# Page numbers loaded unchecked, state copies moved between the prompt's heads, value pages in a ring of six groups

### What does this kernel compute?

```python
past = cache_kv[page_table, :, c].reshape(Bd, past_len, N_KV, HEAD_DIM)   # pages of each sequence, c = 0..3
...
first = jnp.einsum('bnsgd,sdh->bngh', ch, w1[:CMP_STRIDE])                # compression of the cached rows
second = jnp.einsum('bnsgd,sdh->bngh', ch, w1[CMP_STRIDE:])
z = first[:, :-1] + second[:, 1:] + (b1 + jnp.einsum('sd,sdh->h', pe, w1))
return jax.nn.gelu(z) @ w2 + b2
...
o = (gates[0] * o_c + gates[1] * o_s + gates[2] * o_w).astype(h.dtype)    # compressed, selected, window
...
win = jnp.concatenate([state_kv_win, rows[:, :, N_PAGED:]], axis=1)       # its last 512 rows are an output
```

### What was edited?

The 8 state copies leave the compression stage and are issued after each of the first 8 prompt heads' weighing, counted by a semaphore of their own, which only GpSimd's end waits for. The value pages of sequences 1 to 6 go through a ring of six groups: four buffers as before and two in areas that the prompt heads used; groups 4 and 5 wait only for the end of the prompt heads, and group n for the use of group n - 6 in place of n - 4.

```diff
+PAGES = "a page table holds numbers of pages of the pool"
...
+        VG = [vpg[:, 4 * r:4 * r + 4, :] for r in range(NGRP)] + [area(GF, 13696, 4, 256), area(SF, 6656, 4, 256)]
...
+        def page_numbers(eng, b):
+
+            at = b * NPAGE
+            return nc.values_load_multi_w_load_instructions(ptrow[0:1, at:at + NPAGE], engines=[eng.engine], min_val=0,
+                                                            max_val=NPOOL - 1, skip_runtime_bounds_check_because=PAGES)[1]
...
+        def load_values(eng, n):
+
+            r = n % 6
+            if n < 6:
+                eng.wait_ge(m["p_out"], KT)
+            else:
+                eng.wait_ge(m["V_used"], n - 5)
+            _, ns = nc.values_load_multi_w_load_instructions(ptrow[0:1, 4 * n:4 * n + 4], engines=[eng.engine], min_val=0,
+                                                             max_val=NPOOL - 1, skip_runtime_bounds_check_because=PAGES)
+            for k, page in enumerate(ns):
+                src = cache[bass.ds(page, 1), :, 3, :, :].rearrange("a t g d -> t (a g d)")
+                eng.dma_start(VG[r][:, k, :], src).then_inc(V_loaded[r], 16)
...
                 for b in range(1, NB):
-                    ns = [page_numbers(sp, b, g) for g in range(NGRP)]
+                    ns = page_numbers(sp, b)
                     for u in range(2):
                         sp.wait_ge(m["rt_ready"], KT * (b - 1) + 4 * u + 4)
-                        for g in range(NGRP):
-                            load_half(sp, u, g, ns[g], gathered[u])
+                        load_half(sp, u, ns, gathered[u])
...
             for b in range(NB):
                 for j in range(KT):
                     cached_low(b, j)
-                pool.dma_start(outs[5].rearrange("b t c g d -> b (t c g d)")[b:b + 1, 0:(WIN - NQ) * 512],
-                               ins["state_kv_win"].rearrange("b t c g d -> b (t c g d)")[b:b + 1, NQ * 512:]) \
-                    .then_inc(m["stored"], 16)
...
             for u in range(NH):
                 weigh(u)
+                if u < NB:
+                    pool.dma_start(outs[5].rearrange("b t c g d -> b (t c g d)")[u:u + 1, 0:(WIN - NQ) * 512],
+                                   ins["state_kv_win"].rearrange("b t c g d -> b (t c g d)")[u:u + 1, NQ * 512:]) \
+                        .then_inc(m["copied"], 16)
             pool.wait_ge(m["ptrow_loaded"], 16)
-            for b in range(1, NB - 1):
-                for g in range(NGRP):
-                    pool.wait_ge(m["V_used"], NGRP * (b - 1) + g + 1)
-                    load_group(pool, b, g, 3, vpg, V_loaded[g])
+            for n in range(NGRP, NGRP * (NB - 1)):
+                load_values(pool, n)
```

More of the change, by code:

```diff
@@ L315, in program @@
             pt_out o_copied o_turned o_out qbd_ready selb_loaded ptrow_loaded y_turned y_out pool_step
-            imp_taken V_used V_first_loaded x2_loaded act_step vc_ready cold_ready half_loaded half_hi half_ready first_sum""".split()
+            imp_taken V_used V_first_loaded x2_loaded act_step copied vc_ready cold_ready half_loaded half_hi half_ready first_sum""".split()
         m = {n: sem(n) for n in names}
@@ L323, in program @@
         K_loaded = [[sem(f"K_loaded{u}{g}") for g in range(NGRP)] for u in range(2)]
-        V_loaded = [sem(f"V_loaded{g}") for g in range(NGRP)]
+        V_loaded = [sem(f"V_loaded{r}") for r in range(6)]
         win_loaded = [sem("win_loaded0"), sem("win_loaded1")]
@@ L346, in load_keys_group @@
             _, ns = nc.values_load_multi_w_load_instructions(ptrow[0:1, at:at + 4], engines=[eng.engine], min_val=0,
-                                                             max_val=NPOOL - 1)
+                                                             max_val=NPOOL - 1, skip_runtime_bounds_check_because=PAGES)
             for k, n in enumerate(ns):
@@ L359, in load_group, with load_half @@
                 eng.dma_start(page[:, 4 * g + k, :], src).then_inc(loaded, 16)
[L361 to L367, removed]
+        def page_numbers(eng, b):
+            at = b * NPAGE
+            return nc.values_load_multi_w_load_instructions(ptrow[0:1, at:at + NPAGE], engines=[eng.engine], min_val=0,
+                                                            max_val=NPOOL - 1, skip_runtime_bounds_check_because=PAGES)[1]
+        def load_half(eng, u, ns, loaded):
             for k, n in enumerate(ns):
-                eng.dma_start(STG[u][:, 4 * g + k, :, :, :].rearrange("p j c x -> p (j c x)"),
+                eng.dma_start(STG[u][:, k, :, :, :].rearrange("p j c x -> p (j c x)"),
                               compressed[bass.ds(n, 1), u, :, :].rearrange("a p x -> p (a x)")).then_inc(loaded, 16)
+        def load_values(eng, n):
[5 more added lines that the diff above has]
+            _, ns = nc.values_load_multi_w_load_instructions(ptrow[0:1, 4 * n:4 * n + 4], engines=[eng.engine], min_val=0,
+                                                             max_val=NPOOL - 1, skip_runtime_bounds_check_because=PAGES)
+            for k, page in enumerate(ns):
+                src = cache[bass.ds(page, 1), :, 3, :, :].rearrange("a t g d -> t (a g d)")
+                eng.dma_start(VG[r][:, k, :], src).then_inc(V_loaded[r], 16)
         def sp_program(sp):
@@ L506, in pool_program @@
             pool.wait_ge(m["evac_done"], OUTS_DOWN00 + CREDIT)
+            ns = page_numbers(pool, 0)
             for u in range(2):
-                for g in range(NGRP):
-                    load_half(pool, u, g, page_numbers(pool, 0, g), first_gathered[u])
+                load_half(pool, u, ns, first_gathered[u])
             def cached_low(b, j):
@@ L527, in pool_program @@
                     cached_low(b, j)
-                pool.dma_start(outs[5].rearrange("b t c g d -> b (t c g d)")[b:b + 1, 0:(WIN - NQ) * 512],
-                               ins["state_kv_win"].rearrange("b t c g d -> b (t c g d)")[b:b + 1, NQ * 512:]) \
-                    .then_inc(m["stored"], 16)
-            pool.dma_start(outs[7][0, :, 0:HIST - NQ, :], ins["state_conv"][0, :, NQ:, :]).then_inc(m["stored"], 16)
+            pool.dma_start(outs[7][0, :, 0:HIST - NQ, :], ins["state_conv"][0, :, NQ:, :]).then_inc(m["copied"], 16)
             pool.wait_ge(m["rows_out"], 6)
@@ L570, in pool_program @@
                 weigh(u)
+                if u < NB:
+                    pool.dma_start(outs[5].rearrange("b t c g d -> b (t c g d)")[u:u + 1, 0:(WIN - NQ) * 512],
+                                   ins["state_kv_win"].rearrange("b t c g d -> b (t c g d)")[u:u + 1, NQ * 512:]) \
+                        .then_inc(m["copied"], 16)
             pool.wait_ge(m["ptrow_loaded"], 16)
-            for b in range(1, NB - 1):
-                for g in range(NGRP):
-                    pool.wait_ge(m["V_used"], NGRP * (b - 1) + g + 1)
-                    load_group(pool, b, g, 3, vpg, V_loaded[g])
+            for n in range(NGRP, NGRP * (NB - 1)):
+                load_values(pool, n)
             pool.wait_ge(m["kv_stored"], 16)
             pool.wait_ge(m["conv_stored"], 16 * (NB + 1))
-            pool.wait_ge(m["stored"], 16 * (NB + 1 + 2 + NB))
+            pool.wait_ge(m["stored"], 16 * (2 + NB))
+            pool.wait_ge(m["copied"], 16 * (NB + 1))
         def pe_program(pe):
@@ L975, in values @@
                 for g in range(NGRP):
-                    page = vpg if b < NB - 1 else kpg
+                    n = NGRP * b + g
+                    page = VG[n % 6] if b < NB - 1 else kpg[:, 4 * g:4 * g + 4, :]
                     if b == 0:
@@ L979, in values @@
                     elif b < NB - 1:
-                        pe.wait_ge(V_loaded[g], 64 * b)
+                        pe.wait_ge(V_loaded[n % 6], 64 * (n // 6 + n % 6 // 4))
                     else:
@@ L983, in values @@
                     for k in range(4 * g, 4 * g + 4):
-                        mm = value(0, 7 + k, P, page[:, k, :], last=k == NPAGE - 1)
+                        mm = value(0, 7 + k, P, page[:, k - 4 * g, :], last=k == NPAGE - 1)
                     mm.then_inc(m["V_used"], 1)
@@ L1961, in dve_program @@
             dve.wait_ge(m["kv_stored"], 16)
-            dve.wait_ge(m["stored"], 16 * (NB + 1 + 2 + NB))
+            dve.wait_ge(m["stored"], 16 * (2 + NB))
             kept_blocks(0)
```

### What does the profiler show before the change?

How to read it: one execution, slowest core, us unless ns; L and a number is a source line. 1 busy time by engine, 2 the same in 40 slices (tenths; PEclk the granted TensorE clock), 3 DMA queues, 4 the chain that set the end, 5 groups by cost and what they waited for, 6 DMA issues and landing times.

```text
span 1648.2 us, 29574 instructions
## 1 busy us (share of the span) xinstructions
PE 1570.7 (95%) x10587; PEld 1454.7 (88%) x10587; DVE 1016.6 (62%) x1899; ACT 619.5 (38%) x868; POOL 266.6 (16%) x294
## 2 busy tenths in 40 slices
PE   8999999978999899999999999999989888999997
PEld 7999999866777899999999999999655658999997
DVE  6666556699933676665536666555576556766644
ACT  5333334433344443333334333333554442433322
POOL 0000004366777000000002000001224440000000
PEclk9999999889999999999999999998599999999999
DMA  5445447266664334434584443446018874444343
GB/s 193 153 153 194 141 156 255 92 194 207 191 193 153 134 139 144 142 131 151 185 218 151 153 153 129 144 167 225 26 45 269 289 244 139 142 150 141 131 145 103
DMA packets 93400, 266.32 MB, mean 162 GB/s; under 512 B 12368, under 2 KB 62033, under 8 KB 78063
## 3 DMA queue, kind: packets, MB, share of 16 engines
q1 hardware_dynamic: 85791, 233.27, 42.2%
q0 software_dynamic: 7200, 27.73, 4.9%
q10 hardware_dynamic: 320, 4.19, 1.2%
HBM read 261.48 MB, written 12.64 MB: 166 GB/s over the span
## 4 chain that ended last, share of the span: by engine, by line
PE 76%; SPq 6%; DVE 5%; issue 4%; DMA 4%; ACT 3%; POOL 1%; POOLq 1%; DVEq 0%; ACTq 0%
PE PSA L589 22%; PE PSA L591 22%; PE PSA L590 22%; SPq L370 5%; PE PSA L867 2%; PE PSA L959 2%; DVE S_f32r L1440 1%; SPq L364 1%; PE PSA L907 1%; DMA G_f<-in_cache_kv 1%; DMA G_f<-in_cache_cmp 1%; DMA W<-in_w_kv 1%; PE PSA L876 1%; PE PSA L894 1%; PE PSA L927 1%
## 5 line engine op out<-in xcount | busy, mean ns | idle before, releaser
L590 PE MATMUL PSA<-H_f32r,S_f32r 128*128 128x320 f32 (+1 forms) x1952 | 617.0, 316 | 0.0
L589 PE MATMUL PSA<-H_f32r,S_f32r 128*128 128x320 f32 (+1 forms) x1888 | 596.4, 316 | 19.5 <-DVE H_f32r L1580 6.2
L591 PE MATMUL PSA<-H_f32r,S_f32r 128*128 128x320 f32 (+1 forms) x1888 | 591.8, 313 | 0.0
L1440 DVE TENSOR_TENSOR S_f32r<-W,S_f32r 128x2048 fp32r<-128x2048 f32 (+1 forms) x177 | 362.6, 2049 | 115.3 <-ACT S_f32r L1093 107.8
L1093 ACT ACTIVATE S_f32r<-W 128x2048 fp32r<-128x2048 f32 (+1 forms) x177 | 303.4, 1714 | 257.4 <-PE PSA L591 241.1
L589 PEld LDWEIGHTS PSA<-H_f32r,S_f32r 128*128 128x128 f32 x1888 | 357.4, 189 | 26.0 <-issue 14.9
L590 PEld LDWEIGHTS PSA<-H_f32r,S_f32r 128*128 128x128 f32 x1952 | 369.6, 189 | 5.4
L591 PEld LDWEIGHTS PSA<-H_f32r,S_f32r 128*128 128x128 f32 x1888 | 357.2, 189 | 2.9
L590 PE MATMUL PSA<-G_f32r,S_f32r 128*128 128x320 f32 (+1 forms) x832 | 270.4, 325 | 0.0
L589 PE MATMUL PSA<-G_f32r,S_f32r 128*128 128x320 f32 x704 | 218.1, 310 | 0.0
L591 PE MATMUL PSA<-G_f32r,S_f32r 128*128 128x320 f32 x704 | 217.6, 309 | 0.0
(11 more groups left out here) (256 smaller groups left out, 1474.6 us busy)
## 6 DMA issues: line engine op xcount, KB each, us to landing
W<-in_w_up SPq DMA_DIRECT2D x87, 1024.0 KB, 4.8
W<-in_w_down SPq DMA_DIRECT2D x64, 704.0 KB, 4.1
G_f<-in_cache_cmp SPq DMA_DIRECT2D x224, 128.0 KB, 2.3
W<-in_w_pw SPq DMA_DIRECT2D x12, 1024.0 KB, 4.9
G_f<-in_cache_kv POOLq DMA_DIRECT2D x96, 128.0 KB, 4.2
G_f<-in_cache_keys SPq DMA_DIRECT2D x64, 128.0 KB, 3.1
W<-in_win_cache SPq DMA_DIRECT2D x16, 512.0 KB, 7.4
S_f<-in_cache_keys SPq DMA_DIRECT2D x64, 128.0 KB, 3.0
```

The source lines that it names most:

```text
L589: pe.matmul(out, w[0], x[0], start=start, stop=False)
L590: pe.matmul(out, w[0], x[1], start=False, stop=False)
L591: return pe.matmul(out, w[1], x[0], start=False, stop=stop)
L1440: dve.tensor_tensor(lo, raw, hi, ALU.subtract).then_inc(m["lo_ready"], 1)
```

### How fast was the old version?

| what | us |
|---|---|
| median of the timed runs | 1642.55 |
| profiled execution, time of the run / span in the trace | 1649.92 / 1648.2 |
| TensorE busy in the span | 1570.7 (95%) |
| TensorE busy in 305 to 540 us (compression of the cached rows) | 212.03 of 235.00 |
| TensorE busy in 1140 to 1220 us (prompt heads), granted clock 0.70 | 77.78 of 80.00 |
| TensorE busy in 1220 to 1365 us (sequences), granted clock 0.93 | 124.94 of 145.00 |
| SyncE, one issue of line 370, median / longest | 0.333 / 3.282 |
| GpSimd, one issue of line 359, median | 0.537 |
| GpSimd, first issue-side piece to last of one sequence's 16 value pages in the chain (1246.17 to 1261.06) | 14.9 |
| state copies (line 528): issues from 336.0 to 533.1, one issue, median | 0.514 |
| GpSimd's waits at line 565 in 1140 to 1366 us, 15 waits in total | 46.6 |
| HBM traffic per 1/40 of the span around 1112 to 1195 us | 26 and 45 GB/s |

### Did it help?

Faster: a run takes 2.6% less time than it did.

The kernel after takes 1602.72 us (median of 4 runs, 1592.10 to 1607.03) against 1642.68 us before in the same comparison (4 runs): a ratio of 0.9744, 95% interval 0.9692 to 0.9795, that is 34 to 51 us less. The profiled execution took 1607.03 us, its span is 1605.4 us.

What follows compares the result with a forecast made beforehand. The prediction took page-load issue, by SyncE in compression and GpSimd in the sequences, to pace two stages, with TensorE nearly full. It summed 18 + 4 + 6 = 28 us, from 1642.5 to 1614.5, and predicted 1614 us, range 1602 to 1628.

Steps and rivals of the forecast that it cites:

- the three terms: The forecast's saving: 18 us of compression gaps, 4 us for the clock there, 6 us in the sequences' stage; 28 us.
- 18 us of gaps: Compression: SyncE would need some 19 us a sequence, TensorE about 24.5, so TensorE's 20.2 us of waits should close: 18 us.
- 4 us of clock: Compression: TensorE runs at a lower granted clock behind the gaps; closing them should give 4 us more.
- the copies caused the long issues and the long landings: Compression: state copies held for the cause of SyncE's issues up to 3.2 us and a landing after 7.2 us.
- Sequences, forecast 6 us: Sequences' stage: without checks and with two groups loaded ahead, GpSimd's issue falls out of the way: 6 us.
- to count only half of TensorE's 12.5 us of idle time: Sequences' stage: DMA engines already busy 0.85 to 0.94 of the time, so half the idle time counted: 6 us.
- Prompt heads, forecast nothing: Prompt heads: the moved state copies were to change the time by nothing.
- GpSimd's eight extra issues cost nothing that shows: Prompt heads: GpSimd waits 46.6 us there, so it has room for 8 issues of 0.5 us: nothing.
- the copies would find idle DMA engines: Prompt heads: the moved copies find DMA engines idle there, so they cost nothing.

### Why was the prediction right or wrong?

I forecast 28 us less, 1614 us, range 1602 to 1628; measured were 40 us less, 1602.72 us at the median, and by the ratio (0.9744 of 1642.55) 1600.5 us, just under the range. The direction and the places were right; one of the three terms, that of the loop over the sequences, was less than half of what it should have been.

**The main cause of the gain.** In two stages TensorE waited for page loads that were issued too late. In the compression of the cached rows SyncE took about 27 us to issue a sequence's loads, and TensorE needs 23.95 us for a sequence. In the loop over the sequences GpSimd began to issue a sequence's value pages only as TensorE freed their buffers, and its 14.9 us of issue and about 6 us more for the last to land did not fit into TensorE's 15.2 us for a sequence. With both waits gone (20.2 us became 0.3, and 9.6 us became nothing) compression took 189.7 instead of 212.6 us and the sequences 128.5 instead of 143.8 us. Together that is 38.2 us of the 42.8 us between the profiled spans.

**Compression, forecast 18 us of gaps and 4 us of clock: right.** It measured 22.9 us. TensorE's wait for the low parts, which come last before its products, fell by 19.9 us, and the other 3.0 us are the clock's. I had named the checked reads of page numbers and the state copies' traffic as costs to be removed together; the runs show that either removal is nearly enough. The read without the check, with the copies left in the stage, gave 16.7 us; the copies moved away, with the checked reads kept, gave 19.9 us. The chain before gives the sum: from the first read of one sequence at 464.46 us to that of the next at 490.64 us SyncE took 26.2 us, 5.5 us of them for checked reads, 16.5 us for 32 issues at the usual pace, and so about 4.2 us for stretched issues. Without the copies that would be some 22 us, with the unchecked read of about 1 us in place of the checked ones some 21.7 us (estimates from these numbers), both less than TensorE's 23.95 us.

The read itself shows in the traces, before and then after:

```profile
L364 SPq FUSED_REGOPS  x112: 147/147/172, 329.4 to 495.8; - x112
...
L364 SPq TENSOR_LOAD <-ptrow x28: 294/300/1191, 328.2 to 494.7; - x28
```

```profile
L366 SPq TENSOR_LOAD <-ptrow x7: 972/977/3301, 330.2 to 468.5; - x7
```

For 16 page numbers one load of 0.98 us (the first of the stage took 3.3) took the place of four loads of 0.30 us and of register work of 0.15 us for each of the sixteen checks. What one call in place of four gave, and what the missing check, was not tried apart. The Trainium skill's page "DMA: Bandwidth & Descriptors", section "Latency and other measured facts", puts the floor of a `tensor_load` at about 600 ns; here the shortest load of four page numbers took 0.29 us, and the measurement decides.

**That the copies caused the long issues and the long landings: right.** With the copies in the stage SyncE's longest issue was 3.3 to 3.5 us and its longest landing 7.1 to 7.3 us; in the three kernels without them there it was 1.3 to 1.7 us and 3.1 to 3.4 us.

**Sequences, forecast 6 us: wrong, 15.3 us measured.** The step that failed was to count only half of TensorE's 12.5 us of idle time in the six sequences concerned, because the DMA engines were already busy 0.85 to 0.94 of the time. That busy share was no ceiling. Of the 12.5 us, 9.6 us were waits for value pages, and all of them went away; the 3.4 us of idle time that are left are nearly all short waits for ScalarE. The loads that moved 307 GB/s at a share of 0.94 before moved 356 GB/s at 1.05 after, and the kernel before itself had moved 405 GB/s at 1.03 for 2.5 us in its prompt heads, which its trace could have told me. The Trainium skill says on the same page, section "Bandwidth", that a lone core reaches 425 GB/s with transfers of 16 MB; no window read here shows loads alone that fast, but 356 GB/s bears out that 307 GB/s was not the end.

The other part was not in the sum at all: the gaps had also cost clock. In these six sequences TensorE's products were busy 93.5 us at a granted clock of 0.91 to 0.95, and 87.8 us at 1.00 once the gaps were gone: another 5.7 us. In all four kernels without the gaps the clock stood at 1.00 there. I had counted such a term for compression and left it out here.

The ring with every bounds check in place gave the whole 15.3 us, and unchecked loads with the four old buffers gave 13.7 us. Starting two groups earlier hides the issue and the landing; so, nearly, does issuing faster.

**Prompt heads, forecast nothing: 6.4 us less in the trace, but not shown to be the change's.** TensorE stood at half clock there for about 48 us before and 34 us after. A kernel with the copies left out altogether had about 48 us again and took 82.7 us for the stage, one with the copies back in the old place had 34 us and took 76.3 us. What sets the length of that stretch stays open. GpSimd's eight extra issues cost nothing that shows, as forecast: TensorE was idle 2.5 us in the stage with and without the copies there, and without them the whole kernel took 1605.09 us. That the copies would find idle DMA engines was only partly so: the first ran beside key loads, at a DMA busy share of 1.38.

### What carries over to other kernels?

Where one engine's queue paces a stage by a few us, several parts of a change can each cure it alone: their gains don't add up, and the gain ends where the next engine's own period begins (23.95 us a sequence here). A high busy share of the DMA engines is not yet a limit: before discounting a gain for it, ask whether the loads were late because they were slow or because they were issued late. Gaps on TensorE are to be counted twice, as idle time and as work done at a lower granted clock after them; in the sequences that second part was 5.7 us beside 9.1 us of idle time.

### What did the runs show of the hardware?

The DMA busy share can pass 1: 1.05 at 356 GB/s in the sequences, and 1.38 at 550 GB/s in five microseconds (1125 to 1130 us after) in which a state copy ran from HBM to HBM beside key loads. It counts time that packets take, not how much room is left.

Copies of about 1 MB from HBM to HBM, started by GpSimd, slow the loads that SyncE issues meanwhile: an issue of 0.33 us takes up to 3.3 to 3.5 us, and a landing of 2.3 us up to 7.1 to 7.3 us.

The same kernel's runs differ by what the clock grants: the kernel before took 1630.03 us at a mean granted clock of 0.976 and 1649.57 us at 0.964, the kernel after 1592.10 us at 0.981 and 1607.03 us at 0.974. In all five traces the clock stood at half through 20 to 48 us of the prompt heads, and in the trace before TensorE had worked almost without a gap for some 35 us before it rose at 1192 us. What decides when it rises was not tried.
